# The last MLP's up projections: each unit as two token halves, 48 products of 256 columns

## The edit

The units of both up projections, except the first unit of `mupa`, go through a new helper. It computes a unit for tokens 0 to 255 and then for tokens 256 to 511, in the two halves of the same bank, with the same weight slices and the same three products per slice.

```diff
+    def unit_token_halves(pe, b, U, i, u, o, ah, al):
+
+        slot = u % 2
+        pe.wait_ge(lo_ready, b + u + 1 + U * i)
+        for h in range(2):
+            t = slice(256 * h, 256 * h + 256)
+            for k in range(KT):
+                last = mm3(pe, o[:, t], WH[:, slot, k * P:(k + 1) * P], WL[:, slot, k * P:(k + 1) * P],
+                           ah[:, k, t], al[:, k, t], k == 0, k == KT - 1)
+        last.then_inc(unit_done, 1)
...
                     if after is not None and at_start(i, u):
                         arriving_units(pe, first[name], (PS[:, bank, :],), after(pe))
                     else:
-                        unit_fm(pe, first[name], 2, i, u, PS[:, bank + u, :], XH, XL)
+                        unit_token_halves(pe, first[name], 2, i, u, PS[:, bank + u, :], XH, XL)
```

## The program it belongs to

```python
h = rmsnorm(x, ln_mlp_g[l])
x = x + jnp.square(jax.nn.relu(h @ w_mlp_up[l])) @ w_mlp_down[l]
```

## The kernel as it stood

| | before |
|---|---|
| median of 3 runs | 2474.91 us (2472.2 to 2475.5) |
| profiled execution, its own time | 2475.9 us |
| span of the profile | 2474.1 us |
| TensorE products busy | 2443.0 us (99%), 11780 |
| TensorE weight loads busy | 1942.9 us (79%), 11780 |
| VectorE busy | 1417.7 us (57%) |
| ScalarE busy | 985.2 us (40%) |
| granted TensorE clock, mean | 0.996 of full speed |

### Profiler output for the unedited kernel

One profiled execution on the slowest core, in us unless ns is written; L12 is line 12 of the kernel. 1 busy time (PEld: TensorE's weight loads), 2 busy tenths in 40 slices (PEclk: granted clock), 3 DMA queues, 4 the chain that ended last, 5 costly groups with the idle time before them and its releaser, 6 DMA issues.

```text
span 2474.1 us, 33205 instructions
## 1 busy us (share of the span) xinstructions
PE 2443.0 (99%) x11780; PEld 1942.9 (79%) x11780; DVE 1417.7 (57%) x2359; ACT 985.2 (40%) x1715; POOL 193.8 (8%) x326
## 2 busy tenths in 40 slices
PE   9999999999999999999999999899999999999999
PEld 7877787888887876788888787678887568888887
DVE  5765437777426346677752688746647764442432
ACT  4333424433313346443331444734336753431331
POOL 0000000000001013000000110300102540000000
PEclk9999999999999999999999999999999999999999
DMA  4322232333332320333333232042222003332333
GB/s 134 86 77 77 77 106 83 94 100 100 113 94 77 94 77 10 94 102 94 102 111 95 86 97 86 10 152 73 81 74 64 1 10 102 92 95 94 98 98 102
DMA packets 278503, 210.90 MB, mean 85 GB/s; under 512 B 12229, under 2 KB 234098, under 8 KB 278386
## 3 DMA queue, kind: packets, MB, share of 16 engines
q1 hardware_dynamic: 270465, 198.64, 27.2%
q10 hardware_dynamic: 7920, 10.70, 1.3%
HBM read 207.22 MB, written 2.10 MB: 85 GB/s over the span
## 4 chain that ended last, share of the span: by engine, by line
PE 84%; issue 7%; DVE 3%; ACT 2%; DVEq 1%; POOLq 1%; POOL 1%; DMA 0%; ACTq 0%
PE PS L161 15%; PE PS L162 15%; PE PS L163 15%; PE PS L158 10%; PE PS L160 10%; PE PS L159 10%; PE PS L1583 2%; PE PS L1603 2%; PE PS L1612 2%; ACT PB L1654 1%; POOLq L2300 1%; PE PS L2388 1%; DVE TT L737 1%; ACT WH L149 1%; DVEq L673 0%
## 5 line engine op out<-in xcount | busy, mean ns | idle before, releaser
L154 DVE TENSOR_TENSOR WL<-RAW,WH 128x1024 fp32r<-128x1024 f32 x352 | 431.2, 1225 | 709.4 <-ACT WH L149 702.7
L149 ACT ACTIVATE WH<-RAW 128x1024 fp32r<-128x1024 f32 x354 | 374.6, 1059 | 979.5 <-PE PS L160 552.3
L161 PE MATMUL PS<-XH,WH 128*128 128x512 f32 x1512 | 594.6, 393 | 3.7 <-DVE WL L545 2.1
L163 PE MATMUL PS<-XH,WL 128*128 128x512 f32 x1512 | 589.3, 390 | 0.0
L162 PE MATMUL PS<-XL,WH 128*128 128x512 f32 x1512 | 589.0, 390 | 0.0
L161 PEld LDWEIGHTS PS<-XH,WH 128*128 128x128 f32 x1512 | 284.1, 188 | 68.6 <-issue 5.6
L163 PEld LDWEIGHTS PS<-XH,WL 128*128 128x128 f32 x1512 | 284.1, 188 | 59.9
L162 PEld LDWEIGHTS PS<-XL,WH 128*128 128x128 f32 x1512 | 284.2, 188 | 58.1 <-issue 1.0
L158 PE MATMUL PS<-WH,XH 128*128 128x512 f32 x384 | 153.6, 400 | 0.2
L160 PE MATMUL PS<-WL,XH 128*128 128x512 f32 x384 | 150.8, 393 | 0.0
L159 PE MATMUL PS<-WH,XL 128*128 128x512 f32 x384 | 150.6, 392 | 0.0
(11 more groups left out here) (502 smaller groups left out, 3783.2 us busy)
## 6 DMA issues: line engine op xcount, KB each, us to landing
RAW<-in_ffn_w_up SPq DMA_DIRECT2D x88, 512.0 KB, 3.7
RAW<-in_w_in SPq DMA_DIRECT2D x60, 512.0 KB, 3.5
RAW<-in_ffn_w_down SPq DMA_DIRECT2D x44, 512.0 KB, 3.6
RAW<-in_sc_ssm_w_in SPq DMA_DIRECT2D x42, 512.0 KB, 3.7
RAW<-in_w_mlp_up SPq DMA_DIRECT2D x32, 512.0 KB, 3.9
RAW<-in_w_mlp_down SPq DMA_DIRECT2D x32, 512.0 KB, 3.6
RAW<-in_fox_w_in SPq DMA_DIRECT2D x24, 512.0 KB, 3.7
RAW<-in_sc_ssm_w_out SPq DMA_DIRECT2D x16, 512.0 KB, 3.6
```

Source lines behind the costliest of these rows:

```text
L149: act.activation(WH[:, slot, :], RAW[:, slot, :], ACT.Copy).then_inc(hi_ready, 1)
L154: dve.tensor_tensor(WL[:, slot, :], RAW[:, slot, :], WH[:, slot, :], ALU.subtract).then_inc(lo_ready, 1)
L161: pe.matmul(o, wh, ah, start=first, stop=False)
L163: return pe.matmul(o, wl, ah, start=False, stop=last)
```

## Timing with the edit

Run time stayed within half a per cent, up by 0.43%.

| | before | after |
|---|---|---|
| median of 5 runs each | 2474.59 us (2472.2 to 2475.5) | 2484.74 us (2484.01 to 2485.45) |
| ratio | | 1.0043, 95% interval 1.0033 to 1.0053 |
| span of the profile | 2474.1 us | 2482.9 us |
| TensorE products | 11780 | 12524 |
| granted TensorE clock, mean | 0.996 | 0.996 |

The kernel is 10.15 us slower, and 744 products longer in its list, as the change says.

What follows compares the result with a forecast made beforehand. TensorE was taken to bound the kernel, other engines adding nothing. 744 pairs of half products, each 13 ns dearer than the whole one, add 10 us to 2474.9: 2485 us, range 2475 to 2502.

Steps and rivals of the forecast that it cites:

- TensorE alone sets the price: Whole kernel: TensorE bounds it, so only its time counts; weights' DMA, ScalarE and VectorE add nothing; 10 us more.
- The count: 31 of the 32 up units: 744 products of 512 columns removed, 1488 of 256 put in, twice as many weight loads.
- The size of the term: Split up units: a half-size product costs 107 + 13 = 120 ns, a pair 240 instead of 226, 10 us more.
- the reason given for the 13 ns: Up projection products: the 13 ns of 226 that are not columns come with each instruction, so each half pays them.
- the rival that had the 13 ns scale with the columns: Split up units: a half costs 113 ns, loads keep up, time stays 2475 us; within 0.2% was given 0.22.
- The pace of the loads: Weight loads, judged from eleven in the transposes: (1.37 - 0.19) / 10 = 118 ns apart, in agreement with 120 per half.

## Review

### Why the prediction was right in its time and only in part in its reason

The time: 2485 us was forecast, 2484.74 measured.

- That TensorE alone sets the price was right. A unit of the up projection went from 5.44 to 5.76 us, 31 units x 0.32 = 9.9 us, and the kernel lost 10.15. No other engine's wait entered: one third of the new products, 496 of them, waited 0.3 us in all, the others not at all.
- The count was right: 744 products of 512 columns out, 1488 of 256 in.
- The size of the term was right: a half-size product was put at 107 ns of columns + 13 ns = 120 ns, and 120.0 ns were measured.
- The step that failed is the reason given for the 13 ns, that they "come with each instruction". As a sum it holds for the kernel's own full weight loads: products of 512 and 256 columns, and of 384 when units were cut into 384 and 128 tokens, each took 13.3 ns over their columns at 2.4 GHz. But if the instruction brought the cost, twice as many products would cost as much whatever they load. Instead, with the weight slices cut to 64 columns the split unit took 5.44 and 5.60 us against 5.52 unsplit, and with both operands read as bf16 5.44 against 5.40 and 5.44. With lighter loads, twice as many products cost nothing on average, and 226.7 ns of a bf16 product of 512 columns became 113.3 for one of 256.
- So the rival that had the 13 ns scale with the columns was right in its first half as far as light loads go, and wrong in its second: it had the loads keep up.
- The pace of the loads was put at 118 ns, from eleven weight loads of the transposes that span 1.37 us, and this was misread, as the rows below show. That 118 agreed with 120 was luck.
- Measured on these weights, with the products of only 128 columns of that cut, the loads follow one another every 111 ns. That is less than 120, so the loads in a row do not set the time alone; but it is almost as long as the stream of a half-size product.

The loads of those transposes in the kernel before (start us, length us), and the lengths of all loads of their line (ns, min/median/max):

```profile
2115.77 0.14 PEld L621 LDWEIGHTS PS<-IDF,X 128*128 128x128 f32 x1
2116.00 0.90 PEld L621 LDWEIGHTS PS<-IDF,X 128*128 128x128 f32 x8
L621 PEld LDWEIGHTS PS<-IDF,X x160: 137/140/143, 400.3 to 2123.9; 128*128 128x128 f32 x160
```

The first of the eleven loads was issued 0.23 us ahead of the second, and the 0.19 us that the working took off for one record is the length of another line's loads; these last 0.14 us. The eight loads from 2116.00 on are (0.90 - 0.14) / 7 = 109 ns apart.

**The main cause.** A product of 256 columns with a light weight load takes about 113 ns, and its own full fp32r load needs about 111 ns. Before, the same load hid behind a product of 226.7 ns: with 64-column loads those products took 230 ns, no less. Now each product and the next load are nearly equally long, and a product takes 120.0 ns, where with a lighter load it takes 113.3. 6.7 ns x 1488 products = 10.0 us, where 10.15 were measured. What shows that the load is the cause is that a lighter load removes the loss: half the load columns, with the type, the number of products and the moving columns unchanged, gave 113.3 to 116.7 ns and 2474.97 us, a ratio of 1.0004 (0.9995 to 1.0014) to the kernel before, where the change itself has 1.0043. That kernel also fills only half the partitions of its output; the kernel with bf16 operands fills all 128, its loads are recorded at 96 ns in place of 192, and its products took 113.3 ns as well.

The Trainium skill, "TensorE: Matmul & The Clock Gate", section "LDWEIGHTS (loading the stationary operand)", puts a weight load at its columns divided by 1.2 GHz, which is an estimate of 107 ns for 128. The 111 ns measured here are about 4% over it. The same page of the Trainium skill, section "Back-to-back issue gap", says that the spacing of products is set by both the load and the product. The runs agree: products of 256 columns took 120.0 ns with full loads and 113.3 with lighter ones. That section's gap for a product by itself, columns / 2.4 GHz + 2.5 ns, gives 216 ns for 512 columns. It does not hold for these products in a row: 226.7 ns were measured, and the measurement decides.

What stays open is how the load holds the stream up; that it is the nearly equal length of the two is argued from the numbers and not shown. With full loads the products of 512, 384 and 256 columns all took 13.3 ns over their columns (226.7, 173.3, 120.0 ns). One may read that as a cost per product that only full loads bring, or as one sixteenth of the columns plus a loss that grows as the product shrinks towards the load (0, 3.3, 6.7 ns). Full loads do not tell these two apart, and both give the change the same price. Products of 512 columns with light loads speak against the first: they kept 11.7 to 16.7 ns over their columns (225 and 226.7 ns with bf16 operands, 230 with 64-column loads). The kernel before has such products as well, with loads of 16 columns, and with bf16 operands in another stage (start us, length us):

```profile
32.93 0.40 PE L161 MATMUL PS<-XH,SWH 128*16 128x512 f32 x1
...
35.70 0.40 PE L161 MATMUL PS<-XH,SWH 128*16 128x512 f32 x1
...
2117.76 1.24 PE L627 MATMUL PS<-IDB 128*128 128x512 bf16 x5
```

The first are 2.77 / 12 = 231 ns apart, 17 over their columns. The five bf16 products, with a record of 0.38 us each, are (1.24 - 0.38) / 4 = 215 ns apart, only 2 over; they read one packed block of 128 columns four times. So one sixteenth of the columns is no constant either, and what brings the excess of a long product was not isolated. Why 64-column loads gave 113.3 ns in the first up projection and 116.7 in the second was not found.

### What to carry to other kernels

Cutting a product in two was here not a question of a fixed cost per instruction, but of whether each piece still hides its own weight load: with 128 columns of fp32r weights, 512 moving columns hid the load and 256 did not quite (120 ns against 113). Below that the load takes over: products of 128 columns went at 111 ns, about the load's pace, and units cut into 384 and 128 tokens cost 43 us where even halves cost 10. Two terms that agree (120 from the columns, 118 from a load) do not confirm a mechanism, and here the 118 was a misreading; change one of them alone before the reason is carried on.

### What the runs showed of the hardware that was not expected

- The time over the columns is not one constant: with bf16 operands (every second 16-bit word read) 13.3 ns or 11.7 at 512 columns and 6.7 at 256; with full fp32r loads it was 13.3 at 512, 384 and 256.
- A shorter load can make a long product dearer: 512 columns with 64-column loads took 230 ns, with 128-column loads 226.7. The kernel before shows 231 ns with 16-column loads.
- Using the same weight slice in two products in a row saved nothing: 5.76 us per unit in either order, each product with its own load record.
- Weight loads whose records last 188 to 192 ns can follow one another every 111 ns, so a load path whose records are busy all the time (75 of 75 us) may still be faster than it looks: with half the load the records also filled 75 of 75 us.
